# Second LayerNorm of the first half by feature chunk, last eight projection tiles by token tile, x rows and modulation pieces moved in the instruction order

**Profile.** One profiled execution on the slowest core, in us unless ns is written; L12 is line 12 of the kernel. 1 busy time (PEld: TensorE's weight loads), 2 busy tenths in 40 slices (PEclk: granted clock), 3 DMA queues, 4 the chain that ended last, 5 costly groups with the idle time before them and its releaser, 6 DMA issues.

```text
span 1980.8 us, 32893 instructions; the slowest of 8 cores (1976.3 to 1980.8 us)
## 1 busy us (share of the span) xinstructions
PE 1806.0 (91%) x12284; PEld 982.1 (50%) x12284; DVE 855.9 (43%) x1468; ACT 610.6 (31%) x1272; POOL 177.3 (9%) x330
## 2 busy tenths in 40 slices
PE   0148999999999999998989999999999999999997
PEld 0135666575766566554444444444444444444443
DVE  2036664688888836665798000000011000023068
ACT  2036462466667646663346100000000000000000
POOL 2100010101010010101010100110000001000000
PEclk9999999999999999998999999999999999999999
DMA  9999442375846295549793695754543346776575
GB/s 194 169 210 239 97 95 74 68 122 105 157 72 104 44 151 101 97 82 212 235 182 117 100 153 88 121 101 76 107 84 61 68 85 111 155 160 115 120 196 207
DMA packets 67419, 249.39 MB, mean 126 GB/s; under 512 B 8032, under 2 KB 8512, under 8 KB 61888
## 3 DMA queue, kind: packets, MB, share of 16 engines
q0 software_dynamic: 46080, 167.79, 51.2%
q1 hardware_dynamic: 21184, 79.50, 12.1%
HBM read 391.91 MB, written 23.12 MB: 210 GB/s over the span
## 4 chain that ended last, share of the span: by engine, by line
PE 78%; DMA 10%; DVE 5%; ACT 3%; issue 3%; POOL 0%; DVEq 0%; SPq 0%; ACTq 0%; POOLq 0%
PE pp_S L1224 15%; PE pp_ps L1224 15%; PE pp_ps L777 9%; PE pp_ps L773 8%; PE pp_H L1239 6%; PE pp_S L1239 6%; DMA sb_slot<-w_ada 5%; PE pp_ps L1239 4%; PE pp_S L773 2%; PE pp_S L777 2%; PE pp_S L930 2%; PE pp_H L942 2%; DMA sb_x1p<-xs 2%; DMA mscr<-sb_modT 1%; PE pp_ps L1134 1%
## 5 line engine op out<-in xcount | busy, mean ns | idle before, releaser
L1224 PE MATMUL pp_S<-sb_h2T,sb_half 128*128 128x512 bf16 x1408 | 313.4, 381 | 6.6 <-ACT sb_h2T L1283 6.6
L1224 PE MATMUL pp_ps<-sb_h2T,sb_half 128*128 128x512 bf16 x1408 | 311.0, 379 | 0.0
L773 PE MATMUL pp_ps<-sb_hT,sb_half 128*128 128x512 bf16 x1104 | 257.4, 385 | 6.7 <-DVE sb_hT L1755 4.9
L1224 PEld LDWEIGHTS pp_S<-sb_h2T,sb_half 128*128 128x128 bf16 x1408 | 137.6, 98 | 172.1 <-issue 10.0
L1224 PEld LDWEIGHTS pp_ps<-sb_h2T,sb_half 128*128 128x128 bf16 x1408 | 136.9, 98 | 163.9
L773 PEld LDWEIGHTS pp_ps<-sb_hT,sb_half 128*128 128x128 bf16 x1104 | 105.6, 99 | 123.9 <-issue 14.9
L777 PE MATMUL pp_ps<-sb_half,sb_hT 128*128 128x256 bf16 x1344 | 161.2, 274 | 0.1
L2163 DVE TENSOR_TENSOR sb_actT<-sb_sgb,pp_ps 128x512 bf16<-128x512 f32 x44 | 30.3, 688 | 261.9 <-PE pp_ps L1224 261.9
L2163 DVE TENSOR_TENSOR sb_actT<-sb_sgb,pp_S 128x512 bf16<-128x512 f32 x44 | 30.2, 687 | 261.3 <-PE pp_S L1224 261.1
L777 PEld LDWEIGHTS pp_ps<-sb_half,sb_hT 128*128 128x128 bf16 x1344 | 129.0, 98 | 15.3 <-issue 0.4
L1239 PE MATMUL pp_H<-sb_ringE,sb_actT 128*128 128x512 bf16 x528 | 129.5, 379 | 0.0
(11 more groups left out here) (209 smaller groups left out, 2357.4 us busy)
## 6 DMA issues: line engine op xcount, KB each, us to landing
sb_half<-w_f POOLq DMA_DIRECT2D x88, 512.0 KB, 11.9
sb_slot<-w_ada POOLq DMA_DIRECT2D x64, 512.0 KB, 16.0
sb_half<-w_in POOLq DMA_DIRECT2D x64, 512.0 KB, 15.1
sb_ringE<-w_f POOLq DMA_DIRECT2D x44, 512.0 KB, 7.5
sb_xb<-xs SPq DMA_DIRECT2D x16, 1024.0 KB, 18.6
sb_slot<-w_o POOLq DMA_DIRECT2D x20, 512.0 KB, 19.3
sb_adaR<-w_adam POOLq DMA_DIRECT2D x16, 512.0 KB, 9.4
sb_x1p<-xs SPq DMA_DIRECT2D x8, 1024.0 KB, 13.7
```

Of the source, the lines that this page charges most:

```text
L773: mm = pe.matmul(bank, w[:, kc, c0:c0 + 128], hT[tg][:, kc, :], start=kc == 0, stop=kc == 15)
L1224: mm = pe.matmul(ps[b_ + part], slot8[2 * i + part][:, kc, c0:c0 + 128], h2T[:, kc, th_ * 512:(th_ + 1) * 512], start=kc == 0, stop=kc == 15)
```

**Timings so far.**

| | us |
|---|---|
| time, median of 3 runs (lowest to highest) | 1986.73 (1985.85 to 1987.23) |
| the profiled execution's own time | 1982.34 |
| its span, slowest core (all cores 1976.3 to 1980.8) | 1980.8 |
| TensorE busy | 1806.0 (91%) |
| VectorE busy | 855.9 (43%) |
| ScalarE busy | 610.6 (31%) |

**Computes.**

```
h = layernorm(x) * (1 + scale1) + shift1
mix = token_mixer(h)          # attention heads and HGRN2 heads, then @ w_o
x = layernorm(ALPHA * x + gate1 * mix, ln1_g, ln1_b)      # "x1" in the kernel
h = layernorm(x) * (1 + scale2) + shift2                  # "h2" in the kernel
x = layernorm(ALPHA * x + gate2 * swiglu(h), ln2_g, ln2_b)
# swiglu(h) = (silu(h @ Wg) * (h @ Wu)) @ w_ffn_out; D_MODEL 2048, D_FF 5632
```

**Change tried.** Stages 1 to 6 of the recurrence issue the modulation piece M ahead of the gate units G instead of behind them, as stage 7 does already. The loads of x rows 0 and 1 wait for gate unit (3, 11) instead of (3, 15) and go ahead of the load of the gate1 row. The last eight projection tiles run token tile by token tile. For T 0 to 3, h2 is no longer made by two VectorE passes over a row (`h2_c`, `h2_d`) and transposed in bf16: ScalarE normalises the row in f32 (`h2_norm`), TensorE transposes it in f32 a feature chunk at a time (`h2_chunks`), and ScalarE (even chunks) or VectorE (odd chunks) applies scale and shift as one number per feature while it moves 128 x 512 out of PSUM (`h2_chunk`). T 4 to 7 keep the old way, later in the lists.

```diff
@@ order of units (TensorE; VectorE's proj("M", n) moves likewise)
-            if n == 7:
+            if n > 0:
                 unit("M", n)
             unit("G", gr, 4 * tg)
...
-            if n < 7:
+            if n == 0:
                 unit("M", n)
@@ order of projection tiles
-WO = [(nb, T) for nb in range(4) for T in range(4)] + [(nb, T) for nb in (1, 2, 3, 0) for T in range(4, 8)]
+WO = [(nb, T) for nb in range(4) for T in range(4)] + [(nb, T) for nb in (1, 2) for T in range(4, 8)] + [(nb, T) for T in range(4, 8) for nb in (3, 0)]
@@ tiles
+    xn3 = sb("xn3", MIX, [128, 2048], F32)
@@ SyncE
+        s.wait_ge(pe_unit.h, pe_unit.at("G", 3, 11))
+        x1_load(0)
+        x1_load(1)
         s.wait_ge(pe_unit.h, pe_unit.at("M", 7))
         g1_in.inc(s.dma_start(out=g1bc[:], in_=mod_row(2)), "row", by=16)
         s.wait_ge(pe_unit.h, pe_unit.at("G", 3, 15))
-        for T in range(4):
-            x1_load(T)
+        x1_load(2)
+        x1_load(3)
@@ TensorE
+        def h2_chunks(*chunks):
+            for T in range(4):
+                once(a_h2, "n", T)
+            for c in chunks:
+                if c >= 2:
+                    sem, count = chunk_ready(c - 2)
+                    pe.wait_ge(sem.h, count)
+                for T in range(4):
+                    src = xn3 if T == 3 else x1[T]
+                    mm = pe.transpose(ps[6 + c % 2][:, T * 128:(T + 1) * 128], src[:, c * 128:(c + 1) * 128], ident_f[:])
+                pe_tr.inc(mm, "h2c", c)
...
         wo(3, 4)
-        wo(3, 5)
-        h2_tr(0)
-        wo(3, 6)
-        wo(3, 7)
-        h2_tr(1)
         wo(0, 4)
-        wo(0, 5)
-        wo(0, 6)
-        h2_tr(2)
+        h2_chunks(0, 1)
+        for n_, u in enumerate(((3, 5), (0, 5), (3, 6), (0, 6), (3, 7))):
+            wo(*u, 0, 8)
+            h2_chunks(3 * n_ + 2)
+            wo(*u, 8, 16)
+            h2_chunks(*range(3 * n_ + 3, min(3 * n_ + 5, 16)))
         wo(0, 7)
-        h2_tr(3)
-
-        pe.wait_ge(a_h2.h, a_h2.at(3, 1))
+
+        for c in (14, 15):
+            sem, count = chunk_ready(c)
+            pe.wait_ge(sem.h, count)
@@ ScalarE
+        def h2_norm(T):
+            a.wait_ge(a_rs.h, a_rs.at("x1", T))
+            a_ss.inc(act(smt[T][:, 0:1], smt[T][:, 7:8], AF.Identity, scale=nmt[T][:, 0:1]), "nb", T)
+            a.wait_ge(a_ss.h, a_ss.at("nb", T))
+            if T < 3:
+                a.wait_ge(x1_out[T].h, x1_out[T].at("x1"))
+            a_h2.inc(act(xn3[:] if T == 3 else x1[T], x1[T], AF.Identity, scale=nmt[T][:, 0:1], bias=smt[T][:, 0:1]), "n", T)
+        def h2_chunk(c):
+            a.wait_ge(pe_tr.h, pe_tr.at("h2c", c))
+            a_h2.inc(act(h2T[:, c, 0:512], ps[6 + c % 2], AF.Identity, scale=modfm[:, 64 + c:65 + c], bias=modfm[:, 48 + c:49 + c]), "chunk", c)
...
         x1_rstd(1)
+        h2_norm(0)
         z_rstd(3)
         x1_rstd(2)
-        h2_copy(0)
+        h2_norm(1)
         x1_rstd(3)
-        h2_copy(1)
+        h2_norm(3)
+        h2_norm(2)
+        h2_chunk(0)
         z_rstd(4)
-        h2_copy(2)
+        h2_chunk(2)
...
@@ VectorE
+        def h2_chunk(c):
+            v.wait_ge(pe_tr.h, pe_tr.at("h2c", c))
+            v_h2.inc(v.tensor_scalar(out=h2T[:, c, 0:512], in0=ps[6 + c % 2], scalar1=modfm[:, 64 + c:65 + c], scalar2=modfm[:, 48 + c:49 + c], op0=ALU.mult, op1=ALU.add), "chunk", c)
...
         z_tile(0, 4)
         z_mean(4)
-        h2_c(3)
+        h2_chunk(1)
+        z_tile(3, 5)
+        h2_chunk(3)
+        x1_a(4)
+        h2_chunk(5)
         z_tile(0, 5)
         z_mean(5)
-        h2_d(3)
+        h2_chunk(7)
+        x1_b(4)
+        z_tile(3, 6)
+        h2_chunk(9)
...
```

More of the change, by code:

```diff
@@ L98, in unit_order @@
         put(three, [("F", gr, tg, 0), ("F", gr, tg, 1), ("QB", gr, tg, 0), ("QB", gr, tg, 1)])
-        put(three, ([("M", n)] if n == 7 else []) + [("G", gr, 4 * tg + p) for p in range(4)] + ([("M", n)] if n < 7 else []))
+        put(three, ([("M", n)] if n > 0 else []) + [("G", gr, 4 * tg + p) for p in range(4)] + ([("M", n)] if n == 0 else []))
     bank, before, last, i = {}, {}, {}, 0
@@ L416, in mod_row, with chunk_ready @@
         return mflat[which * 2048:(which + 1) * 2048].unsqueeze(0).to_broadcast([128, 2048])
+    def chunk_ready(c):
+        s_ = v_h2 if c % 2 == 1 else a_h2
+        return s_, s_.at("chunk", c)
     def evac(name):
@@ L629, in sp_prog, with x1_load @@
         s.wait_ge(mod_out[1].h, mod_out[1].at("all"))
+        def x1_load(T):
+            x1_in[T].inc(s.dma_start(out=x1[T], in_=xs[1024 + T * 128:1024 + (T + 1) * 128, :]), "x", by=16)
+        s.wait_ge(pe_unit.h, pe_unit.at("G", 3, 11))
+        x1_load(0)
+        x1_load(1)
         s.wait_ge(pe_unit.h, pe_unit.at("M", 7))
         g1_in.inc(s.dma_start(out=g1bc[:], in_=mod_row(2)), "row", by=16)
-        def x1_load(T):
-            x1_in[T].inc(s.dma_start(out=x1[T], in_=xs[1024 + T * 128:1024 + (T + 1) * 128, :]), "x", by=16)
         s.wait_ge(pe_unit.h, pe_unit.at("G", 3, 15))
-        for T in range(4):
-            x1_load(T)
+        x1_load(2)
+        x1_load(3)
         s.wait_ge(pe_o.h, pe_o.at("r", 7, 3))
@@ L1184, in h2_tr @@
             for hf in range(2):
-                if T > 0:
+                if T > 4:
                     pe.wait_ge(a_h2.h, a_h2.at(T - 1, hf))
@@ L1692, in act_prog @@
         x1_rstd(1)
+        h2_norm(0)
         z_rstd(3)
         x1_rstd(2)
-        h2_copy(0)
+        h2_norm(1)
         x1_rstd(3)
-        h2_copy(1)
+        h2_norm(3)
+        h2_norm(2)
+        h2_chunk(0)
         z_rstd(4)
-        h2_copy(2)
+        h2_chunk(2)
+        h2_chunk(4)
+        h2_chunk(6)
         z_rstd(5)
+        h2_chunk(8)
+        h2_chunk(10)
+        x1_rstd(4)
+        h2_chunk(12)
+        h2_chunk(14)
         z_rstd(6)
-        h2_copy(3)
+        x1_rstd(5)
         z_rstd(7)
-        x1_rstd(4)
         tables_silu()
@@ L1707, in act_prog @@
         tables_exp()
-        x1_rstd(5)
+        x1_rstd(6)
         tables_silu()
         silu(1)
[L1711 to L1717, removed]
         tables_exp()
@@ L1720, in act_prog @@
         tables_silu()
+        silu(2)
+        h2_copy(4)
+        silu(3)
+        h2_copy(5)
         silu(4)
@@ L2090, in dve_prog @@
             r_mask(n - 1, 0)
-            if n == 7:
-                proj("M", n)
+            proj("M", n)
             if n >= 2:
@@ L2141, in x1_b @@
             v_mu.inc(v.tensor_scalar(out=smt[T][:, 7:8], in0=smt[T][:, 6:7], scalar1=-1.0 / D, scalar2=None, op0=ALU.mult), "x1", T)
+        def h2_chunk(c):
+            v.wait_ge(pe_tr.h, pe_tr.at("h2c", c))
+            v_h2.inc(v.tensor_scalar(out=h2T[:, c, 0:512], in0=ps[6 + c % 2], scalar1=modfm[:, 64 + c:65 + c], scalar2=modfm[:, 48 + c:49 + c], op0=ALU.mult, op1=ALU.add), "chunk", c)
         def h2_c(T):
-            if T == 0:
+            if T == 4:
                 v.wait_ge(S2_in.h, S2_in.at("row"))
@@ L2154, in h2_d @@
             v.wait_ge(v_h2.h, v_h2.at("c", T))
-            if T >= 2:
+            if T >= 6:
                 v.wait_ge(pe_tr.h, pe_tr.at("h2", T - 2, 1))
+            else:
+                v.wait_ge(pe_tr.h, pe_tr.at("h2c", 15))
             v_h2.inc(v.scalar_tensor_tensor(out=h2row[T % 2][:], in0=x1[T], scalar=nmt[T][:, 0:1], in1=SH2bc[:], op0=ALU.mult, op1=ALU.add), "d", T)
@@ L2221, in dve_prog @@
         z_tile(1, 7)
-        h2_c(0)
+        x1_b(2)
         z_tile(2, 4)
-        x1_b(2)
+        x1_a(3)
         z_tile(2, 5)
-        h2_d(0)
+        x1_b(3)
         z_tile(2, 6)
-        h2_c(1)
         z_tile(2, 7)
-        x1_a(3)
         z_tile(3, 4)
[L2232 to L2238, removed]
         z_tile(0, 4)
         z_mean(4)
-        h2_c(3)
+        h2_chunk(1)
[3 more added lines that the diff above has]
+        h2_chunk(5)
         z_tile(0, 5)
         z_mean(5)
-        h2_d(3)
+        h2_chunk(7)
+        x1_b(4)
+        z_tile(3, 6)
+        h2_chunk(9)
+        x1_a(5)
+        h2_chunk(11)
         z_tile(0, 6)
         z_mean(6)
-        x1_a(4)
+        h2_chunk(13)
+        x1_b(5)
+        z_tile(3, 7)
+        h2_chunk(15)
+        x1_a(6)
         z_tile(0, 7)
         z_mean(7)
-        x1_b(4)
-        x1_a(5)
-        x1_b(5)
+        x1_b(6)
+        x1_a(7)
+        f1_mul(0)
+        x1_b(7)
         h2_c(4)
-        f1_mul(0)
-        x1_a(6)
+        f1_mul(1)
         h2_d(4)
-        f1_mul(1)
-        x1_b(6)
         h2_c(5)
-        x1_a(7)
+        h2_d(5)
         f1_mul(2)
-        h2_d(5)
-        x1_b(7)
         h2_c(6)
+        h2_d(6)
         f1_mul(3)
-        h2_d(6)
         h2_c(7)
+        h2_d(7)
         f1_mul(4)
-        h2_d(7)
         for n_ in range(5, 88):
```

**Estimate beforehand.** The prediction took TensorE to bound the kernel, with two large holes in the output projection. Its terms, -11.4 - 13.0 + 10.2 + 2 = -12.2 us, gave about 1974.5 us, range 1967 to 1983.

**Effect.** Run time went up by 0.99%.

The changed kernel takes 2007.14 us (median) against 1986.73 us: a ratio of 1.0099, 95% interval 1.0085 to 1.0113. It is about 20 us slower. Times are medians of all executions, some of which ran in a slower state with one die at a lower granted clock (two of the changed kernel's five, 2095 and 2108 us); ratios and intervals are of the other executions alone.

A forecast was written before the change was run, and what follows sets the result against it.

The forecast's parts named there:

- The modulation pieces only change place: 0: Recurrence stages 1 to 6: issuing the modulation pieces ahead of the gate units was claimed to cost 0 us.
- The first hole: Output projection, 920 to 940 us: TensorE idle 8.2 us behind late x rows, plus 3.2 us by clock; closing gains 11.4 us.
- The second hole: 1030 to 1050 us, before the first FFN matmul: 9.2 us idle plus 3.8 us by clock; closing gains 13.0 us.
- the transposes: First half's second LayerNorm: 64 transposes become f32, 0.214 us each against 0.055 us in bf16, costing 10.2 us more.
- new waits: TensorE's transposes waiting on chunk evacuations or normalised rows, an added cost of 2 us.
- The way to the other side: ScalarE waits for x1 stores, normalised rows come late, TensorE stalls, clock falls: about 1992 us; chance of slower 0.07.

**Why the prediction was wrong.**

The forecast was 12 us faster (1974.5 us, range 1967 to 1983); the kernel came out about 20 us slower (2007.14 us, ratio 1.0099). The cause is that two of the moves brought TensorE to a weight block before its load could land: the pieces of the modulation vector moved ahead of the gate units, 15.9 us, and the new order of the last eight projection tiles, 14.9 us. With each part taken back or made alone, the ratio adds up like this (each step a difference of two measured ratios, in us of 1986.73; the intervals of the ratios are 0.001 to 0.002 to either side):

| step | ratio after it | us |
|---|---|---|
| x rows 0 and 1 earlier, alone | 0.9953 | -9.3 |
| and the second LayerNorm by chunk | 0.9944 | -1.8 |
| and the last eight tiles by token tile | 1.0019 | +14.9 |
| and the modulation pieces ahead of the gate units (the whole change) | 1.0099 | +15.9 |

**The step that failed first: "The modulation pieces only change place: 0".** A piece is 32 small matmuls on 1 MB of adaLN weights, and all eight pieces share one buffer, so the next piece's load cannot start before the last piece is used. Piece 0 stayed at the end of its stage while piece 1 moved to the middle of the next: the distance between them fell from 24.5 us to about 15 us, and the load took 19.65 us. Three loads of pieces that found no other weight loads of GpSimd under way had landed whole in 7.0 to 9.4 us, the four issued behind other weights in 16.2 to 19.65 us. That made a wait of 6.7 us.

Two more waits, 1.4 and 2.6 us, come from the order of the loads, which the change left as it was: GpSimd issued the loads of pieces 2 and 4 only behind a block of gate weights that waits for the gate units, 12.3 and 10.4 us after the piece before was done (0.5 us before the change, for piece 2). Had the load of piece 2 gone at 743.7 us, 19.65 us would have brought it in about 7 us before it was wanted (771.4), as an estimate; moving these loads ahead of the gate weights was not tried. Together TensorE waited 10.7 us in three places in the slowest core. Its granted clock fell behind the first and the third of them, to 0.82 in 744 to 754 with TensorE busy throughout, where all windows of the stages read 1.00 before; by busy time times missing clock an estimate of that is 5 us. Six waits for ScalarE at the forget gate grew from 3.2 to 8.3 us. These three, 10.7 + 5 + 5.1 = about 21 us, account for the 20.3 us by which the stages grew in that core.

Moved alone, the pieces made the kernel slower by 0.65% (1997.84 us); with the seven later loads left out, 0.18% was left. So the larger part hangs on the loads, though that run does not tell the wait for a piece from what 7 MB of traffic does to other loads. The rest goes with the longer waits at the forget gate, which stood at 8.2 us without the loads too. Why the place does that was not tried. In the whole change the pieces cost more than alone, 0.80%; why, stays open too.

**The step that was missing: the order of the last eight tiles decides when weight blocks are free and when they are wanted.** The prediction gave the order no term. Going token tile by token tile uses the last two blocks of projection weights side by side. So the last block was wanted five tiles after its load could be asked for and not eight (17 us against the 23 us that the load took), and the second FFN block's place came free one tile ahead of the FFN and not four. TensorE waited 6.6 and 8.6 us, and ran at a lower clock right after: 32 matmuls of the FFN took 9.26 us behind the second wait (granted clock 0.72 in 1080 to 1090), where 7.07 us is usual. With the pieces put back and this order undone as well, with VectorE's and ScalarE's lists to match, the kernel went from 1.0019 to 0.9944 of before, and both waits were gone. With only the pieces put back the cores differ the same way: the two with the shortest of these waits (3.9 and 5.8 us together) ended at 1968.7 us or before, the slowest, with 12.1 us, at 1983.5 us.

**The first hole**, TensorE's idle time between 920 and 940 us behind late x rows, was read rightly: two x rows loaded earlier removed VectorE's 11 us of waiting and TensorE's 7 to 8 us behind it. Forecast 11.4 us, measured alone 9.3 us.

**The second hole and the transposes**, the idle time between 1030 and 1050 us in front of the first FFN matmul and the price of making the transposes f32, came out near the forecast as a sum by luck, as both terms were mis-sized. The forecast was 13.0 us gained, 10.2 us paid for f32 transposes and 2 us for new waits, net 0.8 us; measured net 1.8 us, the difference of two ratios whose intervals overlap, so that even its sign is open. The transposes were priced by a row near the start, 0.214 us each. In the projection four of them take 0.43 us (a row of three at 1029.13 and one at 1029.46, the next four from 1029.57 on), 0.109 us each against 0.055 us in bf16. So 64 cost 3.5 us at that rate, 6.7 us less than forecast. The line that the price was taken from shows the lower rate as well, 4.5 us later, in the kernel before (core 6); of the first eight each lasted 417 ns, of the others 273 ns:

```profile
122.90 1.91 PE L803 MATMUL pp_S<-sb_ident_f,sb_xb 128*128 128x128 f32 x8
127.40 1.06 PE L803 MATMUL pp_H<-sb_ident_f,sb_xb 128*128 128x128 f32 x8 [0.34 <-ACT sb_hT L1283]
```

Against this, the hole gave back less: 1.8 + 3.5 = 5.3 us as an estimate, net of new waits, where 11.0 us were forecast. With the x rows, the chunks and the old tile order, the slowest core still waits 2.3 us for the first normalised row, 1.7 us for the second half's copies at the seventh FFN unit, as before, and 3.5 us in five small waits behind chunk evacuations, h2 rows and an FFN result.

**The way to the other side** that the prediction named, that stores of x1 hold up the normalised rows, did not happen: in the slowest core of the changed kernel neither TensorE nor ScalarE waits for a store. There TensorE was already late from the w_o wait. With the pieces and the tile order put back it was not, and there too, in the slowest core, ScalarE waited for VectorE's row sums (15.3 us in 940 to 1060) and for no store.

**What to carry to other kernels.**

Before an instruction that uses a loaded block is moved, write down for that block when its place comes free, how long such a load takes in that stretch of the trace, and when the block is wanted. Moving the use ahead, or the last use of the block before it back, spends that distance, and an average DMA share says nothing about it. Look at the list of the issuing engine too: a load whose use moves ahead of another block's use has to move ahead of that block's load. And take the price of an instruction from the stretch it will run in, by the distance of starts: the same form can cost twice as much right behind a long idle stretch.

**What the runs showed of the hardware.**

- A f32 transpose of 128 x 128 ran at two rates in the same line of the kernel before. From 122.90 us eight took 1.91 us, one started every 0.214 us, each 417 ns long; TensorE had been busy 8.7 of the 61 us from 60 to 121. From 127.40 us eight took 1.06 us, one started every 0.112 us, each 273 ns long, and at 1029 us of the changed kernel it was 0.109 us and 273 ns. The granted clock reads 1.00 in all three stretches, so it does not show the change of rate. The Trainium skill, "TensorE: Matmul & The Clock Gate", section "Wait — 56ns, not 53.3ns?", gives start distances for a cold array that are about twice those of a warm one, which is the factor seen here. The bf16 transpose's 0.055 us here agrees with its warm 55.6 ns; that the array was cold at 123 us is inferred from the factor alone.
- The changed kernel, the same program on all eight cores, spread from 1986.4 to 2005.6 us, where before it spread by 4.5 us. The cores that ended late (2002.9 to 2005.6 us) are those with the long waits for loads: w_f 7.9 to 8.6 us in cores 1, 2, 4 and 7, against 2.2 to 3.1 us in cores 0, 3, 5 and 6. With the pieces put back and the tile order by feature block the spread is 5.3 us.
